# A hybrid attention and RWKV-7 layer on eight cores: state chain summed in PSUM, states kept in compact form

**Trace summary.** How to read it: one execution, slowest core, us unless ns; L and a number is a source line. 1 busy time by engine, 2 the same in 40 slices (tenths; PEclk the granted TensorE clock), 3 DMA queues, 4 the chain that set the end, 5 groups by cost and what they waited for, 6 DMA issues and landing times. The chain is left out here.

```text
span 678.5 us, 8563 instructions; the slowest of 8 cores (671.2 to 678.5 us)
## 1 busy us (share of the span) xinstructions
PE 525.6 (77%) x3194; PEld 455.1 (67%) x3194; DVE 463.0 (68%) x796; ACT 200.4 (30%) x419; POOL 267.2 (39%) x336
## 2 busy tenths in 40 slices
PE   5824789999999996898688486769785587659975
PEld 3624689999999875565366475668774577659832
DVE  0597932945844465866876639897779878986746
ACT  4300465233332233563143122433232311001120
POOL 0192445653550100001892399411398137822100
PEclk9855799999999998897878588677997669779979
DMA  8992021426226563010000200000000000002430
GB/s 246 338 332 66 20 94 63 113 83 192 88 78 175 165 202 108 24 46 1 0 1 0 71 1 24 24 23 1 1 1 0 1 1 1 0 1 89 160 124 31
DMA packets 15113, 50.72 MB, mean 75 GB/s; under 512 B 1504, under 2 KB 4960, under 8 KB 14048
## 3 DMA queue, kind: packets, MB, share of 16 engines
q1 hardware_dynamic: 15072, 50.18, 23.8%
HBM read 44.41 MB, written 5.77 MB: 74 GB/s over the span
## 5 line engine op out<-in xcount | busy, mean ns | idle before, releaser
L659 PE MATMUL PS<-HH,SPLIT 128*128 128x390 f32 x528 | 106.4, 333 | 9.9 <-DVE HL L545 7.7
L659 PEld LDWEIGHTS PS<-HH,SPLIT 128*128 128x128 f32 x528 | 88.1, 194 | 13.9 <-issue 9.5
L1334 POOL TENSOR_TENSOR LEFT<-INV,CST 128x512 f32<-128x512 f32 (+1 forms) x32 | 38.1, 1209 | 108.4 <-PE PS L1516 70.8
L1039 POOL TENSOR_TENSOR XS<-XS,TMP 128x112 f32<-128x112 f32 (+36 forms) x124 | 65.3, 526 | 9.7
L1037 POOL TENSOR_TENSOR TMP<-NT,XS 128x112 f32<-128x112 f32 (+36 forms) x124 | 61.8, 499 | 9.2
L1508 PE MATMUL PS<-PLACE 128*128 128x128 f32 x288 | 48.0, 317 | 16.7 <-DVE PLACE L1422 16.6
L659 PE MATMUL PS<-HL,SPLIT 128*128 128x390 f32 (+1 forms) x264 | 57.9, 328 | 0.0
L553 DVE SCALAR_TENSOR_TENSOR X<-PS,PRM,X 128x128 f32<-128x128 f32 x72 | 19.4, 343 | 54.1 <-ACT X L355 54.1
L1508 PEld LDWEIGHTS PS<-PLACE 128*128 128x128 f32 x288 | 43.5, 229 | 18.5 <-DVE PLACE L1422 18.1
L1422 DVE TENSOR_TENSOR PLACE<-PS,RH 128x512 f32<-128x512 f32 (+1 forms) x60 | 37.1, 633 | 23.5 <-PE PS L1508 21.6
L279 POOL TENSOR_TENSOR SPLIT<-WR,SPLIT 128x1024 fp32r<-128x1024 f32 x11 | 27.8, 2525 | 46.6 <-ACT SPLIT L339 46.6
(11 more groups left out here) (246 smaller groups left out, 1221.7 us busy)
## 6 DMA issues: line engine op xcount, KB each, us to landing
WR<-in_w_slots SPq DMA_DIRECT2D x27, 512.0 KB, 5.3
LEFT<-in_w_ada SPq DMA_DIRECT2D x8, 1024.0 KB, 18.2
keys<-X SPq DMA_DIRECT2D x8, 576.0 KB, 5.2
KR<-keys SPq DMA_DIRECT2D x12, 384.0 KB, 3.9
X<-in_xt SPq DMA_DIRECT2D x8, 520.0 KB, 10.5
RSTD<-in_w_ada SPq DMA_DIRECT2D x4, 512.0 KB, 4.6
LEFT<-in_w_ada SPq DMA_DIRECT2D x4, 512.0 KB, 5.1
CS<-in_consts SPq DMA_DIRECT2D x2, 512.0 KB, 12.2
```

Of the source, the lines that this page charges most:

```text
L659: m = pe.matmul(PS[:, slot_banks(n) + b, 0:hi - lo], w[:, n % 2, k, :], h[:, k, lo:hi], start=(k == 0 and term == 0), stop=(k == KD - 1 an ...
L1039: step = pool.tensor_tensor(XS[:, j + 1:32, 0:left], XS[:, j + 1:32, 0:left], t, ALU.add)
L1334: last = eng.tensor_tensor(dst[u][:, 0:n].rearrange("p g (b n) -> p g b n", b=4), INV[:, p % 2, which, 2 * pos:2 * pos + n, :].unsqueeze(2 ...
```

**Starting point.**

| | before |
|---|---|
| time, median of 3 runs | 680.1 us |
| the profiled execution, time of its slowest core | 678.5 us |
| span that the profile covers | 678.5 us |
| spans of the 8 cores | 671.2 to 678.5 us |
| TensorE busy | 525.6 us (77%) |
| VectorE busy | 463.0 us (68%) |
| ScalarE busy | 200.4 us (30%) |
| GpSimd busy | 267.2 us (39%) |
| mean granted TensorE clock of this core | 0.858 |

**Computes.**

```python
def step(S, inp):
    w_t, k_t, v_t, r_t, kk_t, akk_t = inp
    S = (S * w_t[..., None, :]
         - jnp.einsum('zbhvk,zbhk->zbhv', S, kk_t)[..., None] * akk_t[..., None, :]
         + v_t[..., :, None] * k_t[..., None, :])
    return S, jnp.einsum('zbhvk,zbhk->zbhv', S, r_t)
_, ys = lax.scan(step, S0, xs)
ys = jnp.moveaxis(ys, 0, 2)
y = ys[0] + jnp.flip(ys[1], axis=1)
```

**Modification.** For each chunk, TensorE now forms one 64-column block that holds both terms of the new state, the added one and the mapped old one, in one PSUM accumulation (`pass_on`), head by head in its half of the partitions. VectorE adds the decayed old state in one operation per chunk. The map alone is copied by ScalarE, scaled by `keep`. All seven states of a pair are kept, 64 columns each, and the snapshot flags are multiplied into the core's own `r` once per pair (`RES`); `apply_state` sums over the seven states in PSUM. For this the solved products `ZT` are kept for four duos, the maps `TB` for four, `TOK` gets a third buffer and `INV` has one in place of two.

```diff
--- before.py
+++ after.py
+        TOK = sb("TOK", [P, 2, OTHERS, 2, P])
         m["SB"] = sb("SB", [P, 2, STEP, CH])
+        m["INV"] = sb("INV", [P, 2, 32, 32])
+        m["TOK"] = [TOK[:, 0], TOK[:, 1], sb("TOK3", [P, OTHERS, 2, P])]
 
...
-        flat = lambda c, n: m["TOK"][:, p % 2, c:c + n].rearrange("p c a n -> p (c a n)")
+        flat = lambda c, n: m["TOK"][p % 3][:, c:c + n].rearrange("p c a n -> p (c a n)")
...
-            last = dve.transpose(m["INV"][:, p % 2, k].rearrange("p g n -> p n g"), src)
+            last = dve.transpose(m["INV"][:, k].rearrange("p g n -> p n g"), src)
...
-        spare = m["INV"][:, 1].rearrange("p k a b -> p (k a b)")
+        spare = m["TOK"][2][:, :, :, :].rearrange("p c a n -> p (c a n)")
...
-        ring = RING * 4 * P
-        ZT, W = (g["PLACE"][:, u * ring:(u + 1) * ring].rearrange("p (u n) -> p u n", u=RING) for u in range(2))
-        TB = g["PLACE"][:, 2 * ring:2 * ring + 8 * P].rearrange("p (u n) -> p u n", u=2)
-        S, ST, SF, SBK = sb("S", [P, P]), sb("ST", [P, P]), sb("SF", [P, P]), sb("SBK", [P, P])
-        RE = sb("RE", [P, 2, CH])
+        KEPT_DUOS = RING + 1
+        W = g["PLACE"][:, 0:RING * 4 * P].rearrange("p (u n) -> p u n", u=RING)
+        ZT = g["PLACE"][:, RING * 4 * P:(RING + KEPT_DUOS) * 4 * P].rearrange("p (u n) -> p u n", u=KEPT_DUOS)
+        TB = g["PLACE"][:, (RING + KEPT_DUOS) * 4 * P:KD * 4 * P].rearrange("p (u c n) -> p u c n", u=4, c=2)
+        S = sb("S", [P, OTHERS, HD])
+        RE, RES = sb("RE", [P, 2, CH]), sb("RES", [P, OTHERS + 1, CH])
...
+        solved = lambda d: ZT[:, d % KEPT_DUOS]
+        mapped = PS[:, 7, 0:HD]
...
+                                         INV[:, which, 2 * pos:2 * pos + n, :].unsqueeze(2).broadcast_to((P, n, 4, 32)),
...
+                sp.wait_ge(p_ch, OTHERS * (PAIRS - 1))
...
                         if stage == 0:
                             act.wait_ge(p_zt[u], k + 1)
-                            act.activation(ZT[:, u, 0:n], PS[:, bank(d), 0:n], ACT.Copy).then_inc(a_zt[u], 1)
+                            act.activation(solved(d)[:, 0:n], PS[:, bank(d), 0:n], ACT.Copy).then_inc(a_zt[u], 1)
...
+                        if stage == 5 and not own(d):
+                            e = maps(d)
+                            act.wait_ge(p_tb[u], sum(not own(x) for x in range(u, d + 1, RING)))
+                            if e >= 4:
+                                act.wait_ge(p_ch, chain_count(e - 4))
+                            for c, pos in enumerate(chunks_of(d)):
+                                act.activation(TB[:, e % 4, c], PS[:, bank(d), c * HD:(c + 1) * HD], ACT.Copy, scale=g["prm"]("keep", pos)).then_inc(a_tb, 1)
+                            act.wait_ge(a_tb, chain_count(e))
+                            act.sem_inc(done[u], 1)
...
-                        if stage == 5 and not own(d):
-                            e = maps(d)
-                            dve.wait_ge(p_tb[u], sum(not own(x) for x in range(u, d + 1, RING)))
-                            if e >= 2:
-                                dve.wait_ge(p_ch, chain_count(e - 2))
-                            blk = cst("blocks").unsqueeze(1).broadcast_to((P, n // P, P))
-                            dve.tensor_tensor(TB[:, e % 2, 0:n].rearrange("p (a n) -> p a n", n=P), PS[:, bank(d), 0:n].rearrange("p (a n) -> p a n", n=P),
-                                              blk, ALU.mult).then_inc(d_tb, 1)
-                            dve.wait_ge(d_tb, e + 1)
-                            dve.sem_inc(done[u], 1)
...
+                            dve.wait_ge(d_re, p + 1)
+                            if p:
+                                dve.wait_ge(p_ap, p)
+                            dve.tensor_tensor(RES[:, 0:OTHERS], RE[:, 0].unsqueeze(1).broadcast_to((P, OTHERS, CH)),
+                                              g["prms"]("snap", 0, OTHERS).unsqueeze(2).broadcast_to((P, OTHERS, CH)), ALU.mult)
+                            dve.tensor_scalar(RES[:, OTHERS], RE[:, 1], g["prm"]("back"), None, ALU.mult).then_inc(d_res, 1)
                     if i is not None:
                         R.keys_masked(dve, i)
                         if i % NSTEP == NSTEP - 1:
                             R.own_masked(dve, i)
                     for d, c in passed_on(t):
-                        p, e, pos = d // NDUO, maps(d), chunks_of(d)[c]
+                        p, pos = d // NDUO, chunks_of(d)[c]
                         n = OTHERS * p + pos
-                        B = TB[:, e % 2, (2 * c + 1) * P:(2 * c + 2) * P]
-                        dve.wait_ge(d_tb, e + 1)
+                        dve.wait_ge(p_ch, n + 1)
                         if pos == 0:
                             if p:
                                 dve.wait_ge(p_ap, p)
-                            dve.tensor_copy(S[:, :], B).then_inc(d_s, 1)
-                            dve.wait_ge(d_s, n + 1)
-                            dve.tensor_scalar(SF[:, :], S[:, :], g["prm"]("snap", 0), None, ALU.mult).then_inc(d_sf, 1)
+                            dve.tensor_copy(S[:, 0], mapped).then_inc(d_s, 1)
                         else:
-                            dve.scalar_tensor_tensor(out=ST[:, :], in0=S[:, :], scalar=EM2[:, p, pos:pos + 1], in1=B, op0=ALU.mult, op1=ALU.add).then_inc(d_st, 1)
-                            dve.wait_ge(d_st, n - p)
-                            dve.wait_ge(p_ch, n - p)
-                            dve.scalar_tensor_tensor(out=S[:, :], in0=PS[:, 7, 0:P], scalar=g["prm"]("keep", pos), in1=ST[:, :], op0=ALU.mult, op1=ALU.add).then_inc(d_s, 1)
-                            dve.wait_ge(d_s, n + 1)
-                            dve.wait_ge(d_sf, n)
-                            dve.scalar_tensor_tensor(out=SF[:, :], in0=S[:, :], scalar=g["prm"]("snap", pos), in1=SF[:, :], op0=ALU.mult, op1=ALU.add).then_inc(d_sf, 1)
-                        if pos == OTHERS - 1:
-                            dve.tensor_scalar(SBK[:, :], S[:, :], g["prm"]("back"), None, ALU.mult).then_inc(d_sb, 1)
+                            dve.wait_ge(d_s, n)
+                            dve.scalar_tensor_tensor(out=S[:, pos], in0=S[:, pos - 1], scalar=EM2[:, p, pos:pos + 1], in1=mapped,
+                                                     op0=ALU.mult, op1=ALU.add).then_inc(d_s, 1)
...
+                            dve.wait_ge(g_px, (NDUO - 1) * p)
                             R.inverses_turned(dve, p)
...
-                        o, wu = PS[:, bank(d), c * 2 * P:(c + 1) * 2 * P], ZT[:, u, c * 2 * P:(c + 1) * 2 * P]
-                        pe.matmul(o[:, 0:P], wu[:, 0:P], TOK[:, p % 2, pos, 0], start=True, stop=True)
-                        pe.matmul(o[:, P:2 * P], TOK[:, p % 2, pos, 0], wu[:, P:2 * P], start=True, stop=False)
-                        last = pe.matmul(o[:, P:2 * P], TOK[:, p % 2, pos, 1], VT[:, pos, p, :], start=False, stop=True)
+                        for h in range(2):
+                            last = pe.matmul(PS[halves(h), bank(d), c * HD:(c + 1) * HD], solved(d)[:, (4 * c + h) * HD:(4 * c + h + 1) * HD],
+                                             m["TOK"][p % 3][:, pos, 0, halves(h)], start=True, stop=True)
...
                 def pass_on(d, c):
                     p, e, pos = d // NDUO, maps(d), chunks_of(d)[c]
+                    n = OTHERS * p + pos
+                    tok = m["TOK"][p % 3]
+                    if n:
+                        pe.wait_ge(d_s, n)
+                    if p and pos == 0:
+                        pe.wait_ge(d_y, p)
+                    for h in range(2):
+                        last = pe.matmul(mapped[halves(h)], tok[:, pos, 0, halves(h)], solved(d)[:, (4 * c + 2 + h) * HD:(4 * c + 3 + h) * HD], start=True, stop=False)
+                    for h in range(2):
+                        last = pe.matmul(mapped[halves(h)], tok[:, pos, 1, halves(h)], VT[:, pos, p, halves(h)], start=False, stop=(pos == 0))
                     if pos:
-                        pe.wait_ge(d_tb, e + 1)
-                        pe.wait_ge(d_s, OTHERS * p + pos)
-                        pe.matmul(PS[:, 7, 0:P], TB[:, e % 2, 2 * c * P:(2 * c + 1) * P], S[:, :], start=True, stop=True).then_inc(p_ch, 1)
+                        pe.wait_ge(a_tb, n + 1)
+                        for h in range(2):
+                            last = pe.matmul(mapped[halves(h)], TB[halves(h), e % 4, c], S[halves(h), pos - 1], start=False, stop=True)
+                    last.then_inc(p_ch, 1)
 
                 def apply_state(d):
                     p = d // NDUO
-                    pe.wait_ge(d_re, p + 1)
-                    pe.wait_ge(d_sf, OTHERS * (p + 1))
-                    pe.wait_ge(d_sb, p + 1)
+                    pe.wait_ge(d_res, p + 1)
+                    pe.wait_ge(d_s, OTHERS * (p + 1))
                     if p:
                         pe.wait_ge(d_y, p)
-                    for z, state in enumerate((SF, SBK)):
```

(35 more changed lines are left out.)

**Forecast.** In the scan VectorE and TensorE hand each other work in order, VectorE tighter until about 616 us. About 27 us net leave VectorE; two thirds, 18 us, reach the end: 662 us, range 651 to 675.

**Outcome.** New time over old: 0.9872, so faster.

The changed kernel takes 671.4 us, the one before 679.7 us (medians of four runs each): a ratio of 0.9872, 95% interval 0.9855 to 0.9889, so it is about 8.4 us faster. Forecast were 662 us, at best 651 and at worst 675: the direction and the range held, but less than half of the 18 us came. The forecast gave "faster" a chance of 0.88 and "same" 0.05; a gain of 1.3%, under 2%, counts as the latter.

A forecast was written before the change was run, and what follows sets the result against it.

The forecast's parts named there:

- the 18 us: Whole kernel: gain expected, two thirds of the about 27 us net leaving VectorE, giving 662 us.
- VectorE the tighter engine until late in the scan: Scan, 380 to 640 us: VectorE busy 205 us, TensorE 190; VectorE tighter until about 616 us, then TensorE.
- What leaves VectorE, forecast at 27 us: Scan: evictions (10.1 us) and three operations per link (30.2) go; updates (8.4) and flag products (5.3) come.
- TensorE nearly even: Scan: about 70 narrow matmuls per pair replace 29 wide ones; overlapping halves keep TensorE's time nearly the same.
- the fear of 24 us more: TensorE in the scan: at most 24 us more in all, from 19 against 13 us per pair at most.
- the forecast's slowest case: Narrow matmuls don't overlap, VectorE stands still at each link: 27 us saved, about 32 lost, 685 us; slower had 0.07.
- Two thirds of the freed time reach the end: Whole kernel: 18 of 27 us are gained, as TensorE binds the last stretch and VectorE waits at 28 links.
- the 40.3 us that the forecast took off VectorE: Scan, before additions: sixteen masked map evictions, 10.1 us, and three operations for each of 24 links, 30.2 us.
- The single buffer for the inverses costs nothing: Inverse buffer, one in place of two: no cost expected, as its reader has finished long before.

**Why the prediction was too large.**

**What the change is worth, and the main cause.** The kernel went from 679.7 to 671.4 us. It gained because VectorE, on which TensorE waits, no longer has the masked evictions of the maps and the snapshot updates in its queue: with these two alone taken off VectorE (the evictions moved to ScalarE) and TensorE's program untouched, the kernel before took 666.0 us, 13.6 us less. In that run TensorE's waits for the solve additions fell by only 2.5 us and those for the preparation of later chunks by 6.0, while its busy time fell by 12.4 us for the same matmuls at a granted clock of 0.882 in place of 0.858; how much of the gain comes with the clock is open. It gained less than that because the change gives back about 6 us, mostly at the end of each pair: with the flag product moved, the links cut to their mapped term and the sum cut to one state, all at once, the changed kernel took 665.2 us instead of 671.4. How the 6 us divide is less sure: the three alone gave 1.2, 2.3 and 3.0 us (0.5, 1.6 and 1.9 by the ratios to the kernel before), and only the last stands nearly clear of the uncertainty.

**VectorE the tighter engine until late in the scan: right as to which engine.** It was read from 205 us busy of 260 and from TensorE's waits for the additions. The runs bear out that VectorE's load sets much of the time: 18.2 us less of VectorE's work brought 13.6 us. The Trainium skill, "Perfetto Trace Analysis", section "Identifying the Most-Contended Engine", has one optimize the engine with the highest occupancy first. The trace agrees up to the last 22 us of the solves: there VectorE went from 15.28 to 8.98 us busy and the stretch from 22.40 to 22.30 us.

**What leaves VectorE, forecast at 27 us: right in kind, a little low.** 31.4 us of busy time left. The copy, the first snapshot and the backward state, once per pair, weren't counted (4.6 us before, 0.9 after). The new update took 0.28 us against at most 0.35, and the flag product 1.09 us against 1.1.

**TensorE nearly even: right as a sum, wrong as to place.** TensorE's busy time went from 525.6 to 522.1 us; the fear of 24 us more didn't come true, and the 8 us beyond them that the forecast's slowest case counted had no working. At full clock two maps now take 0.38 us where they took 1.34 (read off the starts of the matmuls), a link 0.64 where it took 0.22 to 0.31, and the application of the state 1.89 where it took 0.45. So matmuls left a place where VectorE waited 2.9 us for them in all, and came to places where it waits longer: its waits on the link grew from 7.3 to 12.5 us, and on the applied state from 1.8 to 8.4 us. The Trainium skill, "TensorEngine Tiling (Array Packing)", section "Key Properties", says that different tiles can load weights and multiply in parallel. The trace agrees: the records of the half-wide matmuls of the applied state follow each other every 56 ns on average, those of the wide ones every 112 ns.

**Two thirds of the freed time reach the end: this is the step that failed.** The forecast took one share, two thirds of 27 us, for all that leaves VectorE, and let the remaining third stand for every loss. Both halves of that were off.

The larger miss is what the change adds. With the flag product moved, the links cut and the sum cut to one state at once, 6.2 us came back (5.9 by the ratios). The forecast named waits at the links but gave them no term of their own; it counted the flag product as VectorE's time only, not as a wait of TensorE (1.59 us at the end of the third pair, where it was 0.44), and it had the sum over the seven states only within a total of TensorE's time, which it set at nearly even.

The smaller one is that the share differs by operation. It was about three quarters for evictions and snapshot updates, 13.6 of 18.2 us. For the operation that decays the old state it was about a tenth: with it left out as well, the kernel took 664.8 us, 1.2 us less than 666.0, for 12.6 us of busy time (with the uncertainty of both runs, up to about a third). It ran just ahead of an operation that waits for the link's matmul, and without it VectorE waits longer there, 10.2 us in place of 4.8. It was 10.6 of the 40.3 us that the forecast took off VectorE.

The pieces close: 13.6 and 1.2 gained, 6.2 given back, 8.6 us, against 8.4 measured. This says no more than that the kernel before without those three kinds of VectorE work and the changed kernel without its three added costs take the same time, 664.8 and 665.2 us; the second also does without added terms that both complete kernels compute, so the true price of what was added may be lower.

**The single buffer for the inverses costs nothing: not tried by itself.** No wait of VectorE for GpSimd stands among its waits in the scan, which speaks for it.

**What to carry to other kernels.**

Where two engines hand work back and forth in order, price an operation by what stands behind it in the queue: here it was worth most of its time where the other engine waits for what comes next, and nearly nothing where its own engine would wait right after it. This rests on one pair of experiments. Before moving work to the other engine, look for the place where it lands, even if its sum stays the same. Putting a side product behind the operations that the other engine is waiting for is no sure gain: at two of three pair ends the flag product, moved so, cost the next step what it saved in its own, and the run gained 1.2 us, within its uncertainty.

**What the runs showed of the hardware.**

A matmul with weights 64 columns wide was hardly quicker on 64 moving columns (the link, lines 1551 to 1557) than on 128 (the applied state, line 1568): 12 records in 0.64 us and 28 records in 1.58 us, 53 and 56 ns each, both at full granted clock, against 112 ns for wide weights on 128 columns. Halving the moving columns gained almost nothing here; the half-wide weights did.

VectorE's operations between buffers in SBUF were at times far longer than usual while GpSimd worked: the snapshot update took 352 ns in the median and up to 1,278 ns. The line's summary in the kernel before (ns: least, median, most), and one such case in its timeline, beside GpSimd's products:

```profile
L1463 DVE SCALAR_TENSOR_TENSOR SF<-S,PRM,SF x24: 350/352/1278, 429.5 to 644.7; 128x128 f32<-128x128 f32 x24
```

```profile
614.64 2.56 POOL L1334 TENSOR_TENSOR LEFT<-INV,CST 128x512 f32<-128x512 f32 x2 [7.77 <-PE PS L1516]
614.79 1.28 DVE L1463 SCALAR_TENSOR_TENSOR SF<-S,PRM,SF 128x128 f32<-128x128 f32 x1
```

Over all eight cores of the kernel before, 24 of the 192 snapshot updates took more than 450 ns, and every one of them ran while GpSimd was at work; of the 120 beside which it was idle none did, their mean was 352 ns. The mean of 465 ns, by which the forecast counted the update, holds such cases. The decay operation, held up in the same way 40 times of 192, was so 47 times in the run without snapshot updates, always beside GpSimd's work, and took 12.6 us in place of 10.3. So part of the time that an operation costs VectorE here can move to another when it is taken away. The Trainium skill, "Trainium Architecture — The Big Picture", section "What this means for kernel authors", has VectorE and GpSimd share a port pair under an exclusive lock; that fits this reading, but no run here took GpSimd's work away.
